# A mixture-of-experts stage with its two-expert blocks spread among the one-expert blocks, its row stores on another queue, and its gated sum on TensorE

### Which function is being tuned?

```python
def grouped_moe(x, router_w, router_b, w_in, w_down):
    ...
    gate = gate / gate.sum(-1, keepdims=True)
    combine = (jax.nn.one_hot(idx, N_EXPERTS, dtype=jnp.float32) * gate[..., None]).sum(1)
    out = jnp.zeros((b * s, d), jnp.float32)
    for e in range(N_EXPERTS):
        gu = xf @ w_in[e]
        h = jax.nn.silu(gu[:, :D_EXPERT]) * gu[:, D_EXPERT:]
        out = out + combine[:, e:e + 1] * (h @ w_down[e]).astype(jnp.float32)
    return out.reshape(b, s, d).astype(x.dtype)
...
        ffn = grouped_moe(x, router_w, router_b, moe_w_in[l], moe_w_down[l])
        x = layer_norm(DEEPNORM_ALPHA * x + ffn, ln_gain[l, 1], ln_bias[l, 1])
```

### What was edited?

The blocks are taken in a fixed order with the first four two-expert blocks between one-expert ones, and all 20 of them run without a test. The stores of `y_d` are issued by ScalarE. GpSimd's waits for the stores are taken from the highest block down. ScalarE builds diagonal matrices of the gates, TensorE multiplies them with the gathered rows, adding both in PSUM, and VectorE adds the PSUM sum to the residual.

```diff
+ORDER = [0, 1, 2, 3, 4, 16, 5, 6, 7, 17, 8, 9, 10, 18, 11, 12, 13, 19, 14, 15] + list(range(20, BLOCKS))
+NS = 20
...
-            def store_y(b):
-                sp.wait_ge(S["y_ev"], 2 * (b + 1))
-                sp.dma_start(y_d[b * P:(b + 1) * P, :], yb[b % 2]).then_inc(y_st[b % 2], 16)
-
...
-            for load in range(WS, NE):
-                load_up(load, load)
-                load_down(load, load)
-                store_y(load - WS)
             used = used_blocks(sp)
...
+            for b in range(WS, BLOCKS):
+                with when_used(sp, used, b) if b >= NS else nullcontext():
+                    for load in loads_of(b):
+                        e = expert_of(sp, load)
                         load_up(load, e)
                         load_down(load, e)
...
-            for b in range(NE - 2, BLOCKS):
-                with when_used(pool, used, b) if b >= NE else nullcontext():
+            for b in reversed(range(NS - 2, BLOCKS)):
+                with when_used(pool, used, b) if b >= NS else nullcontext():
                     pool.wait_ge(y_st[b % 2], 16 * (b // 2 + 1))
...
             def token_rows(i):
                 if i >= 4:
-                    pool.wait_ge(S["fin_sum"], i - 3)
+                    pool.wait_ge(S["fin_rows"], i - 3)
...
                 A(yb[b % 2][:, 0:512], bank[2], ACT.Copy).then_inc(S["y_ev"], 1)
+                act.wait_ge(S["y_ev"], 2 * (b + 1))
+                act.dma_start(y_d[ORDER[b] * P:(ORDER[b] + 1) * P, :], yb[b % 2]).then_inc(y_st[b % 2], 16)
...
+            for b in reversed(range(NS - 1, BLOCKS)):
+                with when_used(act, used, b) if b >= NS else nullcontext():
+                    act.wait_ge(S["down_done"], b + 1)
+            for i in range(NT):
+                for s in range(2):
+                    last = A(diag[:, 2 * i + s, :], C(IDENT), ACT.Copy, scale=gates[:, s, i:i + 1])
+                last.then_inc(S["fin_diag"], 1)
             for i in range(NT):
                 mean, var, minus, rstd = fin_stat(i)
-                junk = pz[i % 2][:, :]
+                junk = pz[1][:, :]
...
             def add_rows(i):
-                v.wait_ge(yg_in[i % 4], 32 * (i // 4 + 1))
-                s = x1[:, i, :]
-                for n, y in enumerate(sum_bufs(i)):
-                    last = STT(s, y, gates[:, n, i:i + 1], s, ALU.mult, ALU.add)
-                    if n == 0:
-                        link(last)
+                v.wait_ge(S["fin_rows"], i + 1)
+                for c in range(2):
+                    part = x1[:, i, c * 512:(c + 1) * 512]
+                    last = TT(part, part, row_bank(i, c), ALU.add)
                 last.then_inc(S["fin_sum"], 1)
...
+            def sum_rows(i):
+                pe.wait_ge(S["fin_diag"], i + 1)
+                pe.wait_ge(yg_in[i % 4], 32 * (i // 4 + 1))
+                if i >= 2:
+                    pe.wait_ge(S["fin_sum"], i - 1)
+                for c in range(2):
+                    for n, y in enumerate(sum_bufs(i)):
+                        last = MM(row_bank(i, c), diag[:, 2 * i + n, :], y[:, c * 512:(c + 1) * 512], start=n == 0, stop=n == 1)
+                last.then_inc(S["fin_rows"], 1)
+
+            for i in range(NT):
+                sum_rows(i)
```

More of the change, by code:

```diff
@@ L180, in layer_kernel @@
             slot_hot slot_sum up_done exp_g gate_step gated h_t h_tev down_done y_ev xg_t xg_tev
-            y_zero x1_scaled fin_sum fin_stat fin_norm fin_ready out_st gb_in ids_ready vchain achain pchain""".split()
+            y_zero x1_scaled fin_diag fin_rows fin_sum fin_stat fin_norm fin_ready out_st gb_in ids_ready vchain achain pchain""".split()
         S = {n: sem(n) for n in names}
@@ L521, in when_used, with expert_of, row_bank @@
             return eng.If(used > 2 * (b - NE))
+        step_loads, load_step, load_src = [], [], []
+        for n, blk_id in enumerate(ORDER):
+            halves = [None] if blk_id < NE else [2 * (blk_id - NE), 2 * (blk_id - NE) + 1]
+            step_loads.append([len(load_step) + j for j in range(len(halves))])
+            load_step += [n] * len(halves)
+            load_src += halves
         def loads_of(b):
-            return [b] if b < NE else [2 * b - NE, 2 * b - NE + 1]
+            return step_loads[b]
         def block_of(load):
-            return load if load < NE else (load + NE) // 2
+            return load_step[load]
+        def expert_of(eng, load):
+            if load_src[load] is None:
+                return ORDER[load_step[load]]
+            half = load_src[load]
+            return eng.value_load(ids[0:1, half:half + 1], min_val=0, max_val=NE - 1)
         def sum_bufs(i):
             return mixT[:, 2 * (i % 4), :], mixT[:, 2 * (i % 4) + 1, :]
+        diag = region(8192, 2 * NT, P)
+        def row_bank(i, c):
+            return bank[4 + 2 * (i % 2) + c]
         def fin_stat(i):
@@ L708, in gather_rows @@
                 pool.indirect_dma_start(xg[b % 2], None, x1_d[:, :],
-                                        bass.IndirectOffsetOnAxis(ap=slot_tok[:, b:b + 1], axis=0)).then_inc(xg_in[b % 2], 16)
-            for b in range(NE):
+                                        bass.IndirectOffsetOnAxis(ap=slot_tok[:, ORDER[b]:ORDER[b] + 1], axis=0)).then_inc(xg_in[b % 2], 16)
+            for b in range(NS):
                 gather_rows(b)
             used = used_blocks(pool)
-            for b in range(NE, BLOCKS):
+            for b in range(NS, BLOCKS):
                 with when_used(pool, used, b):
                     gather_rows(b)
-            for b in range(NE - 2, BLOCKS):
-                with when_used(pool, used, b) if b >= NE else nullcontext():
+            for b in reversed(range(NS - 2, BLOCKS)):
+                with when_used(pool, used, b) if b >= NS else nullcontext():
                     pool.wait_ge(y_st[b % 2], 16 * (b // 2 + 1))
@@ L946, in _ @@
             for b in range(BLOCKS):
-                if b == NE - 2:
+                if b == NS - 2:
                     act.wait_ge(S["ids_ready"], 1)
                     used = used_blocks(act)
-                with when_used(act, used, b) if b >= NE else nullcontext():
+                with when_used(act, used, b) if b >= NS else nullcontext():
                     turned_h(b)
                 if b + 2 < BLOCKS:
-                    with when_used(act, used, b + 2) if b + 2 >= NE else nullcontext():
+                    with when_used(act, used, b + 2) if b + 2 >= NS else nullcontext():
                         xg_copy(b + 2)
-                with when_used(act, used, b) if b >= NE else nullcontext():
+                with when_used(act, used, b) if b >= NS else nullcontext():
                     down_half(b)
                 if b + 2 < BLOCKS:
-                    with when_used(act, used, b + 2) if b + 2 >= NE else nullcontext():
+                    with when_used(act, used, b + 2) if b + 2 >= NS else nullcontext():
                         gate_exp(b + 2)
@@ L1451, in _ @@
             for b in range(BLOCKS):
-                if b == NE - 2:
+                if b == NS - 2:
                     v.wait_ge(S["ids_ready"], 1)
                     used = used_blocks(v)
-                with when_used(v, used, b) if b >= NE else nullcontext():
+                with when_used(v, used, b) if b >= NS else nullcontext():
                     down_half(b)
@@ L1459, in _ @@
                 if b + 2 < BLOCKS:
-                    with when_used(v, used, b + 2) if b + 2 >= NE else nullcontext():
+                    with when_used(v, used, b + 2) if b + 2 >= NS else nullcontext():
                         gated(b + 2)
             def add_rows(i):
-                v.wait_ge(yg_in[i % 4], 32 * (i // 4 + 1))
-                s = x1[:, i, :]
-                for n, y in enumerate(sum_bufs(i)):
-                    last = STT(s, y, gates[:, n, i:i + 1], s, ALU.mult, ALU.add)
-                    if n == 0:
-                        link(last)
+                v.wait_ge(S["fin_rows"], i + 1)
+                for c in range(2):
+                    part = x1[:, i, c * 512:(c + 1) * 512]
+                    last = TT(part, part, row_bank(i, c), ALU.add)
                 last.then_inc(S["fin_sum"], 1)
@@ L1856, in _ @@
             for b in range(BLOCKS):
-                if b == NE - 2:
+                if b == NS - 2:
                     pe.wait_ge(S["ids_ready"], 1)
                     used = used_blocks(pe)
-                with when_used(pe, used, b) if b >= NE else nullcontext():
+                with when_used(pe, used, b) if b >= NS else nullcontext():
                     turn_h(b)
                 if b + 2 < BLOCKS:
-                    with when_used(pe, used, b + 2) if b + 2 >= NE else nullcontext():
+                    with when_used(pe, used, b + 2) if b + 2 >= NS else nullcontext():
                         gather_turn(b + 2)
-                with when_used(pe, used, b) if b >= NE else nullcontext():
```

(5 more changed lines are left out.)

### What does the profiler show before the change?

One profiled execution on the slowest core, in us unless ns is written; L12 is line 12 of the kernel. 1 busy time (PEld: TensorE's weight loads), 2 busy tenths in 40 slices (PEclk: granted clock), 3 DMA queues, 4 the chain that ended last, 5 costly groups with the idle time before them and its releaser, 6 DMA issues.

```text
span 1187.0 us, 18748 instructions
## 1 busy us (share of the span) xinstructions
PE 1078.0 (91%) x7794; PEld 604.0 (51%) x7794; DVE 590.6 (50%) x1030; ACT 375.1 (32%) x733; POOL 91.2 (8%) x82
## 2 busy tenths in 40 slices
PE   7999999999999989898899999999999999998700
PEld 4444434444444877767786454556755454543200
DVE  2130567470000776778689787761643333322258
ACT  0000120210001565565546665552101221211134
POOL 0011000100000101010010010010010000000050
PEclk9999999999999999999899999999789999999855
DMA  8281101000110000000002700006558999999474
GB/s 254 88 327 35 49 23 36 18 0 18 35 36 1 3 2 3 2 2 2 2 3 88 269 20 34 19 19 248 197 219 304 354 356 366 385 340 371 155 260 184
DMA packets 54439, 152.22 MB, mean 128 GB/s; under 512 B 8107, under 2 KB 32972, under 8 KB 47692
## 3 DMA queue, kind: packets, MB, share of 16 engines
q1 hardware_dynamic: 49164, 132.05, 30.7%
q0 software_dynamic: 5184, 18.88, 4.4%
HBM read 123.91 MB, written 27.00 MB: 127 GB/s over the span
## 4 chain that ended last, share of the span: by engine, by line
PE 81%; DVE 11%; DMA 4%; ACT 1%; issue 1%; SPq 1%; POOL 0%; POOLq 0%; ACTq 0%; DVEq 0%
PE pb L1524 24%; PE pb L1824 11%; PE pb L1740 9%; PE pb L1606 8%; PE pz L1848 6%; PE pb L1519 5%; PE pb L1494 4%; PE pz L1679 3%; PE pb L1708 2%; DVE arena L1162 2%; PE pz L1494 2%; DMA mid<-in_moe_w_in 2%; PE pz L1780 2%; PE pz L1663 1%; DVE arena L1468 1%
## 5 line engine op out<-in xcount | busy, mean ns | idle before, releaser
L1524 PE MATMUL pb<-arena 128*128 128x512 f32 x672 | 290.3, 593 | 2.0 <-DVE arena L1005 2.0
L1524 PEld LDWEIGHTS pb<-arena 128*128 128x128 f32 x672 | 127.1, 190 | 161.1 <-issue 159.9
L1740 PE MATMUL pb<-mid,mixT 128*128 128x512 f32 x256 | 118.5, 597 | 0.7 <-DMA mid<-in_w_out 0.7
L1606 PE MATMUL pb<-arena 64*64 64x64 f32 x2944 | 109.0, 224 | 9.3 <-DVE arena L1120 4.6
L1606 PEld LDWEIGHTS pb<-arena 64*64 64x64 f32 x2944 | 97.1, 137 | 24.3 <-DVE arena L1120 7.0
L1431 DVE TENSOR_SCALAR mixT<-mixT 128x256 f32<-128x256 f32 x20 | 5.9, 295 | 147.1 <-ACT mixT L928 105.7
L750 ACT ACTIVATE mid<-pb 128x512 f32<-128x512 f32 x26 | 15.5, 597 | 182.1 <-PE pb L1524 182.1
L1824 PE MATMUL pb<-mid,mixT 128*128 128x512 f32 (+1 forms) x160 | 65.3, 618 | 6.7 <-DMA mid<-in_moe_w_in 6.7
L1740 PEld LDWEIGHTS pb<-mid,mixT 128*128 128x128 f32 x256 | 45.2, 190 | 45.1 <-issue 44.0
L1494 PE MATMUL pb<-cst,arena 128*128 128x128 f32 x352 | 61.7, 292 | 3.0 <-ACT arena L815 2.1
L815 ACT ACTIVATE arena<-pb 128x512 f32<-128x512 f32 (+3 forms) x96 | 46.3, 483 | 42.1 <-PE pb L1494 41.6
(11 more groups left out here) (263 smaller groups left out, 1568.6 us busy)
## 6 DMA issues: line engine op xcount, KB each, us to landing
mid<-in_moe_w_in SPq DMA_DIRECT2D x10, 2048.0 KB, 14.3
arena<-in_w_in SPq DMA_DIRECT2D x21, 512.0 KB, 3.9
vt<-in_moe_w_in SPq DMA_DIRECT2D x5, 2048.0 KB, 14.5
arena<-in_moe_w_in SPq DMA_DIRECT2D x5, 2048.0 KB, 14.7
mid<-in_moe_w_down SPq DMA_DIRECT2D x10, 1024.0 KB, 9.7
y_d<-mixT SPq DMA_DIRECT2D x20, 512.0 KB, 9.7
arena<-in_moe_w_down SPq DMA_DIRECT2D x9, 1024.0 KB, 9.0
qk<-in_moe_w_in SPq DMA_DIRECT2D x8, 1024.0 KB, 13.5
```

Source lines behind the costliest of these rows:

```text
L1524: last = MM(o, wring[:, t % 4, k, :], xT[:, k, half * 512:(half + 1) * 512], start=k == 0, stop=k == KD - 1)
L1606: mm = MM(o[hs, q, :], lhs, rhs, start=first, stop=final)
L1740: last = MM(bank[6 + c], mixT[:, k, i * P:(i + 1) * P], wout[k][:, c * 512:(c + 1) * 512], start=n == 0, stop=n == 7)
```

### How fast was the old version?

| what | value |
|---|---|
| median of three runs | 1184.46 us (1181.36 to 1188.09) |
| profiled execution, its own time | 1188.81 us |
| its span | 1187.0 us |
| TensorE busy | 1078.0 us (91%) |
| VectorE busy | 590.6 us (50%) |
| ScalarE busy | 375.1 us (32%) |
| DMA share, ten stretches of 20 us from 900 to 1100 us | 0.95, 0.94, 1.01, 0.97, 0.97, 1.01, 1.00, 0.99, 1.00, 0.98 |
| DMA rate, the same stretches | 339 to 384 GB/s |
| granted TensorE clock, 900 to 1080 us / 1130 to 1187 us | 1.00 / 0.50 |
| TensorE busy, 1130 to 1187 us | 0.0 us |

### Faster or slower?

Faster: a run takes 1.1% less time than it did.

The changed kernel takes 1175.02 us, the median of five runs (1171.38 to 1175.22); the kernel before takes 1187.94 us, the median of five runs that now include the three known ahead. The ratio is 0.9888, with a 95% interval of 0.9862 to 0.9914: faster by 1.1%, some 13 us. The profiled execution of the changed kernel has a span of 1172.6 us against 1187.0 us.

A forecast was written before the change was run, and what follows sets the result against it. The prediction took nearly full DMA engines to bound the expert stage, since no byte is removed. It summed 5.5 + 2 + 4.5 = 12 us saved, giving 1172.5 us, range 1163 to 1181.

The forecast's parts named there:

- Step 1: Expert stage: spreading the two-expert blocks gains 5.5 us, not some 13, since DMA engines were nearly full; TensorE's waits move to middle blocks.
- about 5 us of room: DMA engines in the expert stage: idle share 0.02 of 200 us plus 0.16 of the last 10 us.
- 1 to 2 us more: End of the expert stage: the last block, now single, has products of 6.9 us instead of the last double's 8.9 us.
- Step 2: Stores of the expert stage: issuing them on ScalarE's queue frees SyncE only of short waits and adds nothing.
- Step 3: Behind the last store: GpSimd's tests of unused blocks, some 2 us, move ahead of the wait in descending order, saving 2 us.
- Step 4: Final sum: moving the two sums per tile from VectorE to TensorE saves 4.5 us net; a tile takes 3.9 us, not 5.0.
- the head of the chain: Start of the final sum: idle TensorE begins at clock 0.50, four products at twice 0.43 us cost 3.4 us once.
- ScalarE's extra 0.5 us: Final sum: ScalarE's chain of statistics, about 3 us a tile, has little room left and may take another 0.5 us.

### Why was the prediction right on the time and wrong on two of its terms?

**Main cause.** The kernel got faster because TensorE no longer waits for weights at the last double blocks (the two-expert blocks, which need two loads). Those waits came from the order in which SyncE issued the loads, not from full DMA engines. Before, the last load was issued at 1089.2 us although its buffer had been free since about 1079 us, since it stood in program order behind a wait for the second products of an earlier block (until 1084.5 us), and then behind a store and the load before it, whose first part the same wait had held up. With SyncE's issues put in the order in which buffers come free, and nothing else changed, the last load left 0.2 us after its buffer was free, TensorE waited for no load, and the kernel before took 1173.97 us instead of 1188.00, a ratio of 0.988, as much as the whole change (0.9888). With the order of blocks alone it was 0.9895. The expert stage, from the first product of block 0 to the last copy of block rows, measured 246.8 us before, 234.6 us after, 233.7 us with the order of blocks alone and 232.0 us with the order of issue alone. The new order of blocks spreads the blocks that need two loads, so that a load held up for a block still arrives before TensorE wants it: that for the last double block went out 21.8 us ahead of its products, where the two late loads before went out 10 and 13 us ahead.

**Where 14.8 us had gone.** The stage with the issues in time and the blocks in their old order is 14.8 us shorter than before. TensorE's two waits for loads were 4.1 and 6.7 us, together 10.8. The rest lies in the clock: behind the waits the mean granted clock was 0.91 from 1080 to 1100 us and 0.78 from 1100 to 1110 us, where it had been 1.00, and the first products of the two double blocks behind the waits took 8.7 and 8.9 us, while with the issues in time those of the same blocks took 6.87 us each at a clock of 1.00: 3.9 us more. So the waits cost about a third more than their length.

**Step 1, the gain of the stage: about 5 us of room, 1 to 2 us more for a single block at the end, 5.5 us counted, with TensorE's waits moved to the middle blocks. Wrong.** The stage gave 12.2 us, and the middle has no wait: from 980 to 1080 us TensorE was busy for 100.00 us. The prediction read the DMA engines' busy share of 0.98 as nearly full, and took the bytes as the limit. With the blocks reordered the same engines moved 425 GB/s over 100 us where they had moved 363, at a share of 1.01 against 0.99. The share could not tell a stream that is paced by its issues from one that is at its limit. The evidence was in the kernel before: one load of 3 MB went out per block, plus one gather and one store of 0.5 MB each, 4.2 MB in 11.4 us, which is 367 GB/s. The 11.4 us were TensorE's time for a block, at 20.00 us busy of 20, and so the measured rate was the rate of asking; how far above it the engines can go, only the changed kernel showed. The Trainium skill, page Perfetto Trace Analysis, section Roofline, puts the bound of a single core's 16 DMA engines at about 435 GB/s; the 425 GB/s seen here agree with it, and the 363 of the kernel before were well under it.

The 1 to 2 us more had the wrong reason too. The prediction took the 8.9 us of the last double block's first products, against 6.9 us of a single one, as the price of a double block. The double blocks ahead of the waits took 7.02 us; the 8.9 us were the lower clock behind the wait, and the last single block of the changed kernel took 7.08. The terms also don't add up to the 5.5 us: 0.02 of 200 us and 0.16 of 10 us are 5.6, with the 1 to 2 us 6.6 to 7.6.

**Step 2, stores on ScalarE's queue "add nothing". Held as far as the time shows.** With this alone the ratio was 0.9996 (0.9981 to 1.0012), and with the order of blocks alone on a single queue DMA moved 424 GB/s, as with two. In the traces, though, the natural order, with the double blocks last, and with stores on ScalarE's queue had stages of 243.5 and 243.8 us against 246.8, as one of TensorE's two waits was away, so up to 3 us may lie there; with the new order, which leaves no such wait, it was 234.6 us against 233.7 without. The Trainium skill, page DMA: Bandwidth & Descriptors, section Issuing engines are not separate DMA queues, says that DMAs started by ScalarE, SyncE or GpSimd run on the same 16 engines and that a second issuer saves only the issuing sequencer's time; the 424 and 425 GB/s agree.

**Step 3, GpSimd's waits in descending order: 2 us. Right in the traces, not settled in the time.** From the landing of the last store to the first gather it was 2.4 us before and 0.26 us after, and from the end of the last copy 6.9 and 4.8 us. The tests of blocks that aren't used now run while the last store is under way. No run has this alone. Added to the new order of blocks together with ScalarE's issuing of the stores, it brought the time from 1177.49 to 1177.26 us only; added in the natural order together with the sum on TensorE, both brought it from 1188.43 to 1182.62 us, 5.8 us. Neither tells what it is worth by itself.

**Step 4, the sum on TensorE: 4.5 us net. Right way, too large.** (Its terms, 8 us saved less 3.4 and 0.5 us, give 4.1.) The sum gave 2.4 us between the traces of before and after, and 2.6 us when it alone was put back on VectorE. The mis-sized term is the head of the chain. The prediction took four products at 0.43 us each, doubled for the half clock: 3.4 us. But 0.43 us is the time of one instruction, and each float32 product is two: the trace has 64 matrix instructions for the 32 products of the eight tiles. So from the start of the first tile's products to VectorE's first addition it took 6.4 us, at a mean granted clock of 0.54 from 1120 to 1130 us and 0.77 from 1130 to 1140 us. From the second tile on VectorE's additions followed each other after 3.7 us, close to the 3.9 predicted and to be compared with 5.0 us before; from its first addition to its last step VectorE took 33.9 us instead of 43.0, which is 9 us saved against the 8 predicted. VectorE still sets that pace, with TensorE just beside it, though the chain of waits runs along TensorE: from 1150 to 1160 us VectorE was busy for 9.93 us and TensorE for 8.57. ScalarE's extra 0.5 us did not show.

**The sum.** Predicted were 5.5, 2 and 4.5 us, 12 in all. The traces show 12.2, 2.1 and 2.4 us, less 2.3 us by which the execution profiled after came later to its first expert product: 14.4 us of span. That the 12 us named lie near the 12.9 us between the medians is luck: a stage taken 6.7 us too small stood beside a sum on TensorE taken 2.1 us too large and a start 2.3 us later, for which no run shows a cause. The 1172.5 us named lie 2.5 us below the 1175.02 us measured because the kernel before took 1187.94 us in the fuller set of runs instead of 1184.46, 3.5 us more, while the gain was 0.9 us larger. The times bear out the main term, not the small ones: the order of blocks alone gave 11.0 us (1188.53 to 1177.49, ratio 0.9895), and the whole change with its three further parts a ratio of 0.9888, with intervals that overlap.

### What carries over to other kernels?

Before calling a stretch bound by DMA, ask what sets the time of a round. Here it was TensorE, busy all the time at 11.4 us a block; the rate was then the bytes of one round by that time, and a busy share of 0.99 said nothing of how much more the engines could move. Then look at the issuing engine's timeline: for each load compare the time of issue with the time at which its buffer was free, since one wait in a program-ordered queue holds up everything behind it. Count instructions and not calls when a matrix product is priced from a row, and reckon that a wait of TensorE can cost more than its length, here a third more, by the lower clock of the products behind it.

### What was not expected of the hardware?

The mean busy share of the 16 DMA engines was 0.99 at 363 GB/s and 1.01 at 425 GB/s over the same 100 us, and with the stores on a second queue, in the natural order of blocks, 0.95 at 360 GB/s. So between 0.95 and 1.01 it had no fixed relation to the rate here; what the difference consists of, no run here shows. Why TensorE's first wait went away with the stores on ScalarE's queue was not settled either: the load concerned was issued 2.5 us later than before (1076.83 against 1074.31 us), in an execution whose stage began 3.1 us later, so 0.6 us earlier in the stage. It was there in time for products that began about 11 us after its issue, where before it took about 14 us.
